# Issuing the next sequence's pages to compress ahead of this sequence's pages to attend to, in the same DMA queue

## The chip, the cores and the metric

The kernel runs on one core of a Trainium2 chip. The metric is the device time of one execution in microseconds; the median of several executions is compared. A profiled execution gives the trace: for each engine the start and the length of its instructions, what ended each wait, and what the DMA queues moved. Names in the trace: PE is the matrix engine (PEld its weight loads), DVE the vector engine, ACT the scalar engine, POOL the general engine, SP the engine that issues most DMAs here; SPq is SP's instruction queue.

## What is computed

One step of a two-layer decoder for a prompt of 512 tokens and, with the same weights, for 8 sample sequences of 4 new tokens, each with a past of 2048 tokens. Layer 0 is sparse attention, layer 1 a gated delta rule; each layer also has cross attention to 256 memory tokens, an output projection and a feed-forward block. The change touches layer 0 for the samples. Their past lies in pages of 128 tokens, 16 to a sequence, found through a page table:

```python
past = cache_nsa_kv[page_table].reshape((DB, past_len) + cache_nsa_kv.shape[2:])
...
kc = compress_blocks(kv_full[:, :, 0], pe_k, w1_k, w2_k)
vc = compress_blocks(kv_full[:, :, 1], pe_v, w1_v, w2_v)
...
o_cmp = jnp.einsum('bkgtn,bnkd->btkgd', p_cmp.astype(dt), vc)
...
top_s, top_i = lax.top_k(imp, min(SLC_TOPN, ns))
...
kb = kv_full[:, :, 2].reshape(B, ns, SLC_BLOCK, NSA_KV_HEADS, D).transpose(0, 3, 1, 2, 4)
vb = kv_full[:, :, 3].reshape(B, ns, SLC_BLOCK, NSA_KV_HEADS, D).transpose(0, 3, 1, 2, 4)
...
o = g[..., 0:1] * o_cmp + g[..., 1:2] * o_slc + g[..., 2:3] * o_win
```

The first two sets of rows are compressed (blocks of 32 tokens, stride 16, so 127 compressed rows), and the new tokens attend to them; sums of these probabilities choose 16 of 32 blocks, whose rows stand in the other two sets; a third attention goes over the last 512 tokens. So each sequence needs two halves of each of its 16 pages: the rows to compress and the rows to attend to.

## The kernel before, in words

Every engine has a program of its own, written out by hand; semaphores order them. All matmul weights stream through a ring of four buffers, loaded by SP. After the input projection of layer 0 comes the prompt's attention (24 units), then the samples' attention, one sequence after another, then the output projection and the rest.

**The samples on PE** (`pe_nsa_sample`). For sequence s = 0 to 7, in this order: `new_rows(s)`; `scores(s)`, which waits for the pages to attend to and for the window rows of s (semaphore `in_pages`; its matmuls are L942 to L946); then the compression of sequence s + 1 in four quarters of 16 matmuls (`compress`, L902), the first of which waits for the pages to compress of s + 1 (`in_cmp`), laid between `importance(s)`, `turn_window(s)` and `window_values(s)`; then `values(s)` (L974 to L986) and `compressed(s + 1)` (L911, L914). Sequence 0 is compressed during the prompt stage. Sequence 7 has nothing to compress after it.

**The samples on SP.** One in-order queue issues all loads of pages. `places(s)` reads 16 entries of the page table from the on-chip tile `page_table` into SP registers (`value_load`: each becomes a TENSOR_LOAD, a FUSED_REGOPS and a SEQ_ASSERT, all on L487). `pages(...)` then issues 16 DMAs of 128 KB (L492), each with its address from one register. Before, `sequence(s)` for s = 1 to 7 does, in order: read the 16 places once; wait until the compression that used the same buffer is done (`w1_used`); issue the 16 pages to compress; wait until the attention that used the other buffer is done (`prompt_done` for s = 1, `so_done` for s from 2); issue the 16 pages to attend to; issue the window rows, 512 KB (`window`, L512). Buffers are double: `page_cmp[s % 2]`, `page_kv[s % 2]`, `wcache[s % 2]`. For s = 1 the pages to compress are issued during the prompt stage, and SP then stands at `prompt_done` until the prompt's last unit.

After sequence 7 SP waits for `smax_ready` (a maximum of sequence 7 on DVE) and loads the next weights (L478).

Of the kernel before, what the change touches and what calls it, by code (L numbers as in the profile page):

```python
# [23 lines left out]
P = 128  # L24
D = 1024
KT = D // P
TP, NS, DT = 512, 8, 4
# [50 lines left out]
def view(ap, *shape):  # L78

    if len(shape) < 2:  # L80
        return ap
    names = "abcd"[:len(shape)]
    return ap.rearrange(f"p ({' '.join(names)}) -> p {' '.join(names)}", **dict(zip(names[1:], shape[1:])))
# [39 lines left out]
def build(nc, x_in, mem_in, w_in, common_in, prompt_in, sample_in, gdn_in, pages_in, win_in, mcache_in, conv_in,  # L123
          state_in, table_in, y_out, kv_out, win_out, conv_out_p, conv_out_s, state_out_p, state_out_s, mem_out):
    with ExitStack() as ctx:
# [10 lines left out]

        top = Arena(sbuf, 0, TOTAL)
        _, C = top.table(COMMON)
        common_ap = sbuf[:, 0:COMMON.size]
        xT = top.take(KT, TT_)  # L140
# [42 lines left out]
        page_kv, page_cmp = [[view(sbuf[:, lo:lo + 4096], NPAGE, 2 * P) for lo in (at, at + 8192)]  # L183
                             for at in (big0, big0 + 4096)]
# [137 lines left out]
        in_cmp = [sem(f"in_cmp{s}") for s in range(2)]  # L322
        in_pages = [sem(f"in_pages{s}") for s in range(2)]
# [105 lines left out]
        def read_out(U, which):  # L429

            signal, order = (act_read, BY_ACT) if which in BY_ACT[kinds[U]] else (dve_read, BY_DVE)
            return signal, sum(len(order[k]) for k in kinds[:U]) + order[kinds[U]].index(which) + 1
# [28 lines left out]
        @block.sync  # L461
        def _(sp):
            sp.dma_start(common_ap, common_in).then_inc(in_common, 16)
            sp.dma_start(memT, mem_in).then_inc(in_mem, 16)

            def panel(i):
                slot = i % 4
                if i >= 4:
                    f = free_at[i - 4]
                    if f == "w1":  # L470
                        sp.wait_ge(w1_used, NS)
                    elif f == "window":
                        sp.wait_ge(so_done, NS)
                        for b in range(2):
                            sp.wait_ge(win_stored[b], 16 * (NS // 2))
                    else:
                        sp.wait_ge(*f)
                sp.dma_start(ring[slot], w_in[src[i]]).then_inc(in_panel[slot], 16)  # L478

            panel(0)  # L480
            sp.dma_start(xT, x_in).then_inc(in_x, 16)
            for i in range(1, 4):
                panel(i)
            sp.dma_start(pages_sb[:, :], table_in).then_inc(in_table, 16)

            def places(s):
                return [sp.value_load(pages_sb[0:1, s * NPAGE + p:s * NPAGE + p + 1], min_val=0, max_val=NPHYS - 1)  # L487
                        for p in range(NPAGE)]

            def pages(s, at, to, cols, landed):  # L490
                for p in range(NPAGE):
                    sp.dma_start(to[s % 2][:, p, :],  # L492
                                 pages_in[bass.ds(at[p], 1), :, cols].rearrange("a p n -> (a p) n"))\
                        .then_inc(landed[s % 2], 16)

            def sequence(s):

                at = places(s)
                if s >= 3:
                    sp.wait_ge(w1_used, s - 1)  # L500
                pages(s, at, page_cmp, slice(0, 2 * P), in_cmp)
                if s == 1:
                    sp.wait_ge(prompt_done, 24)
                if s >= 2:
                    sp.wait_ge(so_done, s - 1)
                pages(s, at, page_kv, slice(2 * P, 4 * P), in_pages)
                if s >= 2:
                    sp.wait_ge(win_stored[s % 2], 16 * (s // 2))
                window(s)

            def window(s):
                sp.dma_start(wcache[s % 2], win_in[s]).then_inc(in_pages[s % 2], 16)  # L512

            for i in range(4, 14):
                panel(i)
                if i == 8:
                    sp.wait_ge(memn_ready, 2 * KT)
                    sp.wait_ge(mem_stored, 32)
                    sp.dma_start(mcache[0], mcache_in[0].rearrange("s p n -> p s n")).then_inc(in_mcache, 16)
                if i == 10:  # L520
                    sp.wait_ge(in_table, 16)
                    pages(0, places(0), page_cmp, slice(0, 2 * P), in_cmp)
            sp.wait_ge(prod_done, 7 * NSA_U)
            window(0)
            pages(0, places(0), page_kv, slice(2 * P, 4 * P), in_pages)
            sp.wait_ge(mix_mem, 5)
            sp.dma_start(prompt_ap, prompt_in).then_inc(in_prompt_t, 16)
            sp.wait_ge(w1_used, 1)
            sp.wait_ge(psum_ready, 2)
            sp.dma_start(sample_ap, sample_in).then_inc(in_sample_t, 16)  # L530
            for s in range(1, NS):
                sequence(s)
            for i in range(15, wbase["gdn_in"] + 14):
                if i == 15:
                    sp.wait_ge(smax_ready, NS)
                panel(i)
                if i == wbase["gdn_in"] + 3:
                    sp.wait_ge(prod_done, 7 * ubase["gdn_in"])
                    sp.wait_ge(*read_out(ubase["gdn_in"] - 1, "c21"))
                    sp.wait_ge(sq_used, KT + 2)  # L540
                    sp.dma_start(mkv[1], mem_out[1]).then_inc(in_mkv1, 16)
                    sp.dma_start(gdn_ap, gdn_in).then_inc(in_gdn_t, 16)
                    sp.dma_start(cbuf, conv_in).then_inc(in_conv, 16)
                    sp.dma_start(mcache[1], mcache_in[1].rearrange("s p n -> p s n")).then_inc(in_mcache, 16)
            for i in range(wbase["out1"], wbase["out1"] + 4):
                panel(i)
            for h in range(GH):
                if h == 0:
                    sp.wait_ge(conv_done, 20)
                    sp.wait_ge(mix_mem, 10)  # L550
                    sp.wait_ge(conv_stored, 32)
                if h == 1:
                    sp.wait_ge(prod_done, 7 * ubase["out1"])
                if h == 3:
                    sp.wait_ge(kq_done, 8)
                    sp.wait_ge(tr_ready, 8)
                sp.dma_start(sg[h], state_in[h].rearrange("p (a s) v -> p a s v", a=2)).then_inc(in_state[h], 16)
            for i in range(wbase["up1"], n_panels):
                panel(i)
            for k in range(KT):  # L560
                sp.wait_ge(h_ready, 2 * KT + k + 1)
                sp.dma_start(y_out[:, k, :], hT[:, k, :]).then_inc(y_stored, 16)
            sp.wait_ge(y_stored, 16 * KT)
# [652 lines left out]
        def lengths_by_token(pe):  # L1216
            pe.wait_ge(gat_ready, 2)
            for ci, (R, cols, _, _) in enumerate(CHUNKS):
                last = pe.transpose(bank(7)[0:R, 16 * ci:16 * ci + 2 * GH], gsq[0:2 * GH, 0, cols],
                                    ident[0:2 * GH, 0:2 * GH])  # L1220
            last.then_inc(pe_step, 1)
# [92 lines left out]
        def spread_prompt(pe, c):  # L1314
            pe.wait_ge(cn_rec, 1)
            if c >= 2:
                pe.wait_ge(cn_ready, c - 1)
            for ci, (R, cols, _, _) in enumerate(CHUNKS[0:4]):
                last = pe.matmul(bank(c % 2)[:, cols], rinv[:, ci, c:c + 1].to_broadcast([P, P]), ident,
                                 start=True, stop=True)  # L1320
            last.then_inc(cn_bc, 1)
# [1449 lines left out]
```

## Time and profile before

| What | Before |
|---|---|
| Median of 3 executions | 1997.31 us (1995.83 to 1998.23) |
| The profiled execution | 2001.48 us, span 1999.7 us |
| Busy over the span | PE 95%, DVE 52%, ACT 26%, POOL 2% |
| PE busy in 356 to 548 us (samples 0 to 6) | 178.42 of 192.00 us, granted clock 0.99 |
| DMA engines in the same stretch | share 0.60, 181 GB/s |
| PE busy in 548 to 575 us (sample 7) | 12.99 of 27.00 us, granted clock 0.68 |

Busy shares are of matmul instructions in flight, and SP has no busy time in such a table, because reading registers and issuing DMAs are not counted as busy. What SP does is read from its own rows: the chain of work that ended last, the waits, and the start times of its DMA instructions. The granted clock is given as a share of TensorE's full rate: 1.00 is 2.4 GHz and 0.50 is 1.2 GHz, and a value between is a mean over the stretch.

### The profile page before, as it was taken

The page shows a single profiled execution, that of the slowest core. Times are in us where ns is not written, and L with a number is a line of the kernel's source. Part 1 is how long each engine was busy: PE and PEld are TensorE (multiplying, and loading weights), DVE is VectorE, ACT ScalarE, POOL GpSimd, SP SyncE. Part 2 cuts the span into 40 slices and gives each one's busy share as a digit, 9 for nine tenths or more (in the row PEclk, how much of TensorE's full clock was granted, in tenths as well). Part 3 has the DMA queues.
Part 4 walks back from the last instruction along what each step waited for, and adds up shares of the span by engine and source line. Part 5 has one row for each costly group of instructions (what it writes and reads, how often), then busy time and mean ns, then how long its engine had stood idle before and what let it go on. Part 6 is the DMA issues. An engine that isn't in the chain of part 4 may idle for free.

```text
span 1999.7 us, 26775 instructions
## 1 busy us (share of the span) xinstructions
PE 1893.6 (95%) x10027; PEld 1522.5 (76%) x10027; DVE 1049.5 (52%) x2334; ACT 520.3 (26%) x1294; POOL 39.5 (2%) x48
## 2 busy tenths in 40 slices
PE   7999999998979999999989999899998999999997
PEld 6788555666758888888877787688876888888885
DVE  4441777655565444454446665456555544444444
ACT  2221777233312212100012523333341212210000
POOL 0000000000001000000010000000000000000001
PEclk9999999999989999999999999999998999999998
DMA  6532200566422222222233112100012122222211
GB/s 229 190 129 64 80 1 1 169 195 184 149 106 84 85 85 84 73 78 83 85 121 136 64 64 68 74 1 1 32 41 72 66 85 85 84 85 85 85 64 45
DMA packets 60801, 175.46 MB, mean 88 GB/s; under 512 B 6529, under 2 KB 39442, under 8 KB 47362
## 3 DMA queue, kind: packets, MB, share of 16 engines
q1 hardware_dynamic: 58050, 163.05, 24.4%
q0 software_dynamic: 2624, 10.70, 1.3%
q8 instruction: 81, 1.33, 0.3%
q14 instruction: 46, 0.38, 0.1%
HBM read 160.80 MB, written 12.93 MB: 87 GB/s over the span
## 4 chain that ended last, share of the span: by engine, by line
PE 82%; DVE 6%; SPq 5%; ACT 4%; issue 3%; DMA 1%; POOL 0%; DVEq 0%; POOLq 0%; ACTq 0%
PE psum L1818 58%; PE psum L1341 5%; SPq L492 3%; PE psum L758 2%; PE psum L902 2%; SPq L487 1%; PE psum L739 1%; ACT sbuf L802 1%; PE psum L721 1%; DVE sbuf L1677 1%; PE psum L1796 1%; PE psum L641 1%; PE psum L1899 1%; PE psum L1893 1%; PE psum L1931 1%
## 5 line engine op out<-in xcount | busy, mean ns | idle before, releaser
L1818 PE MATMUL psum<-sbuf 128*128 128x272 f32 x5152 | 1196.1, 393 | 4.5 <-ACT sbuf L2093 1.4
L1818 PEld LDWEIGHTS psum<-sbuf 128*128 128x128 f32 x5152 | 972.7, 190 | 215.6 <-issue 11.3
L1341 PE MATMUL psum<-sbuf 128*128 128x128 f32 (+3 forms) x1020 | 125.8, 279 | 12.4 <-DVE sbuf L1661 5.2
L1341 PEld LDWEIGHTS psum<-sbuf 128*128 128x128 f32 (+3 forms) x1020 | 118.7, 191 | 19.5 <-DVE sbuf L1661 6.0
L2043 ACT ACTIVATE sbuf<-sbuf 128x544 f32<-128x544 f32 x32 | 20.8, 651 | 396.9 <-DVE sbuf L2387 387.5
L902 PE MATMUL psum<-sbuf 128*128 128x256 f32 x448 | 106.7, 389 | 7.1 <-DMA sbuf<-in_pages 7.1
L2266 DVE TENSOR_TENSOR sbuf<-sbuf 128x512 f32<-128x512 f32 x92 | 63.4, 689 | 81.4 <-PE psum L1818 73.6
L902 PEld LDWEIGHTS psum<-sbuf 128*128 128x128 f32 x448 | 82.8, 190 | 24.0 <-DMA sbuf<-in_pages 8.1
L2270 DVE TENSOR_TENSOR sbuf<-sbuf 128x512 f32<-128x512 f32 x92 | 63.8, 693 | 52.2 <-PE psum L1818 50.5
L1520 ACT ACTIVATE sbuf<-psum 128x384 f32<-128x384 f32 (+2 forms) x84 | 40.2, 480 | 106.0 <-PE psum L1341 80.8
L2279 DVE TENSOR_TENSOR sbuf<-sbuf 128x512 f32<-128x512 f32 x92 | 63.1, 686 | 0.0
L2271 DVE TENSOR_TENSOR sbuf<-sbuf 128x512 f32<-128x512 f32 x92 | 63.1, 685 | 0.0
L2129 ACT ACTIVATE sbuf<-psum 128x272 f32<-128x272 f32 x32 | 12.8, 399 | 192.0 <-PE psum L1818 192.0
L2415 DVE SCALAR_TENSOR_TENSOR sbuf<-sbuf 128x1088 f32<-128x1088 f32 x32 | 41.4, 1293 | 36.7 <-ACT sbuf L2129 36.6
L802 ACT ACTIVATE sbuf<-sbuf 128x512 f32<-128x512 f32 (+3 forms) x96 | 52.4, 547 | 0.0
L758 PE MATMUL psum<-sbuf 128*64 128x128 f32 x480 | 41.4, 293 | 7.0 <-ACT sbuf L815 7.0
L851 DVE CUSTOM_DVE_ANT_0 sbuf<-psum,sbuf 128x512 f32<-128x512 f32 (+3 forms) x96 | 47.0, 548 | 0.2 <-issue 0.2
L2387 DVE TENSOR_TENSOR sbuf<-sbuf,psum 128x272 f32<-128x272 f32 x40 | 17.6, 439 | 55.8 <-PE psum L1818 55.8
L573 POOL TENSOR_TENSOR sbuf<-sbuf 128x544 f32<-128x544 f32 x24 | 27.9, 1164 | 949.9 <-ACT sbuf L2043 949.9
L2376 DVE TENSOR_TENSOR sbuf<-sbuf,psum 128x272 f32<-128x272 f32 x40 | 17.6, 439 | 52.9 <-PE psum L1818 52.9
L2374 DVE TENSOR_TENSOR sbuf<-sbuf,psum 128x272 f32<-128x272 f32 x40 | 17.5, 439 | 50.2 <-PE psum L1818 50.2
L739 PE MATMUL psum<-sbuf 128*128 128x128 f32 x240 | 38.7, 300 | 5.2 <-DVE sbuf L868 5.2
(390 smaller groups left out, 2026.9 us busy)
## 6 DMA issues: line engine op xcount, KB each, us to landing
sbuf<-in_w SPq DMA_DIRECT2D x100, 1024.0 KB, 4.9
sbuf<-in_pages SPq DMA_DIRECT2D x256, 128.0 KB, 2.4
sbuf<-in_mcache SPq DMA_DIRECT2D x2, 4096.0 KB, 15.4
sbuf<-in_win SPq DMA_DIRECT2D x8, 512.0 KB, 4.8
out_win_o<-sbuf POOLq DMA_DIRECT2D x8, 512.0 KB, 3.0
sbuf<-in_state SPq DMA_DIRECT2D x6, 512.0 KB, 5.7
out_state_s<-sbuf POOLq DMA_DIRECT2D x6, 512.0 KB, 3.1
sbuf<-in_x SPq DMA_DIRECT2D x1, 2176.0 KB, 11.9
```

Source lines behind the costliest of these rows:

```text
L492: sp.dma_start(to[s % 2][:, p, :], pages_in[bass.ds(at[p], 1), :, cols].rearrange("a p n -> (a p) n"))\
L739: last = pe.transpose(pt[:, P * r:P * (r + 1)], s_sb[n % 3][:, r, P * q:P * (q + 1)], ident)
L758: mm(o, vn[:, br, q, 64 * kv:64 * kv + 64], ptp[(groups(n) + q) % 3][:, 2 * br + kv, :], start=q == br == 0, stop=False)
L802: f(s_sb[n % 3][:, r, 0:nk], s_sb[n % 3][:, r, 0:nk], ACT.Exp, bias=st[:, r:r + 1], scale=-1.0, accum_out=st[:, 8 + r:9 + r])
L851: dve.tensor_tensor_reduce(s[:, r, 0:nk], bank(r)[:, 0:nk], PT["dist"][:, TP - nk:TP], slope(r % 2), -NEG, ALU.add, ALU.min, st[:, r:r + 1 ...
L902: last = mm(bank(6 + kind)[:, 2 * P * half:2 * P * (half + 1)], w1[kind][:, 8 * half + lp, :], page_cmp[s % 2][:, :, P * kind + 16 * lp:P ...
L1341: last = mm(bank(pair[x])[0:rows, width * (h - h0):width * (h - h0 + 1)], lhs(h), rhs(h), start=True, stop=True)
L1818: ins = mm(to, lhs(k), rhs(k), start=first and k == 0, stop=k == 3, skip_group_check=True)
L2266: tt(ws[0], w_[:, :, 0, P:2 * P], w_[:, :, 1, P:2 * P], ALU.add).then_inc(wsum_ready, 1)
L2270: tt(ws[1], ws[0], w_[:, :, 0, 0:P], ALU.subtract).then_inc(wsum_ready, 1)
L2271: tt(w_[:, :, 0, P:2 * P], w_[:, :, 0, 0:P], w_[:, :, 0, P:2 * P], ALU.subtract).then_inc(wsum_ready, 1)
L2279: tt(ws[2], w_[:, :, 1, 0:P], ws[1], ALU.subtract).then_inc(wsum_ready, 1)
```

## The change

The body of `sequence(s)` is split in two functions, and the loop calls them in another order: pages to compress of s + 1, then pages to attend to of s. Both functions call `places(s)`, each for itself, after their wait.

```diff
-            def sequence(s):
-
-                at = places(s)
+            def to_compress(s):
                 if s >= 3:
                     sp.wait_ge(w1_used, s - 1)
-                pages(s, at, page_cmp, slice(0, 2 * P), in_cmp)
+                pages(s, places(s), page_cmp, slice(0, 2 * P), in_cmp)
+
+            def to_attend(s):
                 if s == 1:
                     sp.wait_ge(prompt_done, 24)
                 if s >= 2:
                     sp.wait_ge(so_done, s - 1)
-                pages(s, at, page_kv, slice(2 * P, 4 * P), in_pages)
+                pages(s, places(s), page_kv, slice(2 * P, 4 * P), in_pages)
                 if s >= 2:
                     sp.wait_ge(win_stored[s % 2], 16 * (s // 2))
                 window(s)
...
+            to_compress(1)
             for s in range(1, NS):
-                sequence(s)
+                if s > 1 and s < NS - 1:
+                    to_compress(s + 1)
+                to_attend(s)
+                if s == 1:
+                    to_compress(2)
```

On SP, at the end of the prompt stage (sequence 1), the program before goes from the pages to compress straight to the wait for the prompt and the pages to attend to:

```order
L492 ISA
L492 DMA sbuf<-in_pages 128x256
L492 ISA [waits prompt_done]
L492 DMA sbuf<-in_pages 128x256
...
L512 DMA sbuf<-in_win 128x1024
L487 TENSOR_LOAD page_table
```

The program of the change reads the 16 places a second time, behind that wait:

```order
L492 DMA sbuf<-in_pages 128x256
L487 TENSOR_LOAD page_table [waits prompt_done]
L487 ISA x2
...
L492 ISA
L492 DMA sbuf<-in_pages 128x256
...
L512 DMA sbuf<-in_win 128x1024
L487 TENSOR_LOAD page_table
```

Sixteen pairs of rows (a TENSOR_LOAD and "ISA x2") have come between the wait and the first page to attend to.

On SP, later, from the window rows of one sequence to those of the next. Before, one reading of the table serves both sets of pages (here sequence 3: pages to compress after `w1_used`, pages to attend to after `so_done`):

```order
L512 DMA sbuf<-in_win 128x1024 [waits win_stored0]
L487 TENSOR_LOAD page_table
L487 ISA x2
...
L492 ISA [waits w1_used]
L492 DMA sbuf<-in_pages 128x256
...
L492 ISA [waits so_done]
L492 DMA sbuf<-in_pages 128x256
...
L512 DMA sbuf<-in_win 128x1024 [waits win_stored1]
```

In the change (here pages to compress of sequence 4, then pages to attend to of sequence 3) each set has a reading of its own, and both waits stand on its first TENSOR_LOAD:

```order
L512 DMA sbuf<-in_win 128x1024 [waits win_stored0]
L487 TENSOR_LOAD page_table [waits w1_used]
L487 ISA x2
...
L492 ISA
L492 DMA sbuf<-in_pages 128x256
...
L487 TENSOR_LOAD page_table [waits so_done]
L487 ISA x2
...
L492 ISA
L492 DMA sbuf<-in_pages 128x256
...
L512 DMA sbuf<-in_win 128x1024 [waits win_stored1]
```

What moved: the pages to compress went ahead by one sequence in the queue, and a second reading stands between the two sets. Over the program SP has 112 TENSOR_LOADs more (832 rows become 1056 in the list without waits). The other engines' programs are the same.

## Rows read from the trace of the kernel before

**Rows 1.** Chain of work that ended last, 354 to 404 us: shares by line.
```profile
by line: SPq L492 46.2%; SPq L487 29.9%; issue 21.2%; SPq L512 1.7%; PE psum L761 0.8%; DVE sbuf L874 0.6%
```

**Rows 2.** Waits of PE, 355 to 548 us: us in total, times, longest.
```profile
PE psum L902 <- DMA sbuf<-in_pages: 7.1, 4, 2.7
PE psum L983 <- ACT sbuf L1074: 2.4, 4, 0.6
```

**Rows 3.** SP's own waits, 200 to 356 us.
```profile
SPq L492 <- DVE sbuf L874: 138.4, 1, 138.4
```

**Rows 4.** SP's own waits, 355 to 570 us.
```profile
SPq L478 <- DVE sbuf L1168: 34.6, 1, 34.6
```

**Rows 5.** Timeline of SP, 195 to 600 us: start, length, what.
```profile
363.59 0.43 SPq L512 DMA_DIRECT2D sbuf<-in_win  x1
373.53 18.29 SPq L492 DMA_DIRECT2D sbuf<-in_pages  x32
391.87 0.43 SPq L512 DMA_DIRECT2D sbuf<-in_win  x1
401.77 18.03 SPq L492 DMA_DIRECT2D sbuf<-in_pages  x32
419.84 0.43 SPq L512 DMA_DIRECT2D sbuf<-in_win  x1
429.69 17.27 SPq L492 DMA_DIRECT2D sbuf<-in_pages  x32
447.00 0.43 SPq L512 DMA_DIRECT2D sbuf<-in_win  x1
457.24 17.34 SPq L492 DMA_DIRECT2D sbuf<-in_pages  x32
474.63 0.43 SPq L512 DMA_DIRECT2D sbuf<-in_win  x1
484.99 17.44 SPq L492 DMA_DIRECT2D sbuf<-in_pages  x32
502.48 0.43 SPq L512 DMA_DIRECT2D sbuf<-in_win  x1
512.71 16.65 SPq L492 DMA_DIRECT2D sbuf<-in_pages  x32
529.41 0.42 SPq L512 DMA_DIRECT2D sbuf<-in_win  x1
```

**Rows 6.** Timeline of PE, 345 to 600 us; idle time before it in brackets.
```profile
382.20 1.94 PE L942 MATMUL psum<-sbuf 128*64 128x512 f32 x8
385.37 3.75 PE L902 MATMUL psum<-sbuf 128*128 128x256 f32 x16
...
408.43 1.95 PE L942 MATMUL psum<-sbuf 128*64 128x512 f32 x8
...
440.69 3.75 PE L902 MATMUL psum<-sbuf 128*128 128x256 f32 x16 [2.06 <-DMA sbuf<-in_pages]
...
496.97 5.42 PE L902 MATMUL psum<-sbuf 128*128 128x256 f32 x16 [2.68 <-DMA sbuf<-in_pages]
...
521.44 1.94 PE L942 MATMUL psum<-sbuf 128*64 128x512 f32 x8
...
547.69 1.94 PE L942 MATMUL psum<-sbuf 128*64 128x512 f32 x8
```

**Rows 7.** SP instructions of L487, 195 to 600 us: ns min/median/max.
```profile
L487 SPq TENSOR_LOAD <-page_table x112: 260/267/1339, 197.8 to 512.0; - x112
L487 SPq FUSED_REGOPS  x112: 147/147/159, 198.1 to 512.3; - x112
L487 SPq SEQ_ASSERT  x112: 18/18/18, 198.3 to 512.5; - x112
```

**Rows 8.** DMAs of the window rows, whole run: time to landing.
```profile
DMA to landing us min/median/max: 3.6/4.8/5.1
```

**Rows 9.** DMAs of pages, whole run (L492): time to landing.
```profile
DMA to landing us min/median/max: 2.0/2.4/4.0
```

**Rows 10.** Busy us of PE, PEld, DVE, ACT, POOL; granted clock; DMA share, GB/s.
```profile
497.00:500.40 3.40, 3.40 (x10) 2.79 (x11) 3.18 (x13) 0.50 (x2) 0.00 (x0) 0.64 0.85 231
```

## Prediction

> **What bounds the kernel now.** PE is busy 95% of the span, but the change touches only the stretch in which the samples attend, 356 to 575 us, so I read that stretch alone. First the chain of work that ended last, from 354 to 404 us: nearly all of it runs through SP's queue, 46.2% page DMAs, 29.9% page-table reads, 21.2% small steps between them [rows 1]. So here SP ends last, not PE. Second, SP's own waits, to see whether it is held up by somebody. It waits once for the prompt's last unit [rows 3], and after that for nothing until 34.6 us behind the last window DMA, for sequence 7's maximum [rows 4]. In between it never stops for a free buffer: it issues as fast as it can and is still late. Third, SP's timeline gives its rate [rows 5]: from the first page of sequence 2 (373.53) to that of sequence 7 (512.71) is 139.18 us, 27.8 us per sequence. Fourth, PE's rate where it waits for no DMA: scores to scores is 26.23 us (382.20 to 408.43) and 26.25 us (521.44 to 547.69) [rows 6]. SP needs 27.8 where PE needs 26.2. The difference comes out as four waits of PE at the first matmul of a compression, 7.1 us together [rows 2], and 1.7 us in which the 16 matmuls behind the longest of them, 2.68 us, took 5.42 instead of 3.75 us [rows 6] at a lower granted clock, 0.64 on the mean of 497.0 to 500.4 us [rows 10].
>
> One SP sequence has three parts [rows 5]. From the end of a window issue to the first page issue, the reading of 16 places: 9.51, 9.47, 9.42, 9.81, 9.93, 9.80 us, mean L = 9.66. The 32 page issues: mean of the six stretches 17.50 us, so 8.75 per 16. The window issue: 0.43. Together 27.6.
>
> **The change part by part.** *Order.* Counting SP's sets of 16 pages from the start of the sample stage: before, PE can compress s + 1 when set 2s + 1 has landed (pages to attend to of s come one set earlier). After, the pages to attend to of s are themselves set 2s + 1 for s from 2 to 6, and the pages to compress of s + 1 one earlier. Neither order lets PE pass with fewer sets. The order only moves the wait from the compression to the scores, which stand 3.17 us earlier in PE's program (382.20 to 385.37 [rows 6]) and need the window rows too, whose landing takes 4.8 us from issue [rows 8] against 2.4 for pages [rows 9].
>
> *Second reading.* Each of the seven sequences now reads its 16 places twice, 112 reads more. All seven new readings stand behind the prompt's end: the first is behind the wait for `prompt_done`, where SP used to have its registers filled already. What does a reading cost? The instructions alone are 16 x (267 + 147 + 18) ns = 6.9 us [rows 7]; start to start, with the steps between, it is L = 9.66. I take L, because it is the same code in the same queue right behind the same DMAs. Lower bound 6.9 (if all time between instructions were to vanish); upper bound 10.7, one more of the longest read, 1339 ns [rows 7], per set. Nothing covers it: SP is in order and, as shown, never waits in this stretch. A gain from reading is excluded, since nothing is removed: 16 places x 7 sequences are still read for the first set.
>
> *New waits.* The wait for the buffer of the pages to compress of s + 1 now stands ahead of the pages to attend to of s, and these would be held up by it. It is satisfied at the end of the compression of s - 1. By the times below that is (s = 3) about 412 us, and SP arrives at about 429; later sequences have some 10 us or more in hand too. Price nothing; without that cover it would be added to the scores.
>
> *Sum.* SP stays issue-bound, so its times simply add up. The window issue of sequence 1 goes from 363.59 to 373.25 and lands at 378.1, before PE's scores at 382.20: free, 4 us in hand. The pages to compress of sequence 2 are then issued 383.3 to 392.1 and land at 394.0; PE wants them at 385.37 and waits 8.6. From sequence 2 on a pair of sets costs 27.6 + 9.66 = 37.3 us. The window issue of sequence 7 goes from 529.41 to 529.41 + 7 x 9.66 = 597.0, that of sequence 6 is half a pair earlier, 597.0 - (0.43 + 9.66 + 8.75) = 578.2; going back by 37.3 each, that of sequence 2 is at 429.0. So the scores of 2 to 6 start at 433.8, 471.1, 508.4, 545.7, 583.0. PE is ready about 9 us before each, 37.3 - 26.2 - 1.7. The 1.7 is the lower clock after the standstill, once per sequence as after the 2.68 us wait; it is covered by SP except in the last lap: from scores 6, nothing holds sequence 7 (its window lands at 601.8), so its scores start at 583.0 + 26.2 + 1.7 = 610.9 instead of 547.69 [rows 6]. That is +63.2 us; as a formula 6 L + 5.2. The old waits of 7.1 + 1.7 are inside it: they are swallowed by the new ones. Behind that point nothing changes: sequence 7 has no compression, and SP, free at 597.4, still waits for its maximum, 628 by then.
>
> The profiled execution took 2001.48 us, 4.2 above the median of 1997.31; I add the difference to both: 2064.7 with the profile, 2060.5 in the median.
>
> **The rivals.** *A, the clock stays low.* The forecast charges one short spell per standstill. Row: after 2.68 us of idle, 16 matmuls lost 1.7 us, and the next sequence was back to 26.25 us [rows 6, 10]. If the ~9 us standstills kept the clock at 1.2 GHz through a whole sequence, its four compression quarters of 3.75 us would double: at least 26.2 + 15.0 = 41.2 us, more than SP's 37.3, and PE would set the pace. Scores 7 would start at or after 433.8 + 5 x 41.2 = 639.8, +92, median about 2089. It decides when the loss per sequence passes 11.1 us. Against it: once work was dense the rate came back within one group. The Trainium skill (TensorE: Matmul & The Clock Gate, section "HAM oscillation") describes this: a loop whose idle gap drops the clock starts every burst at half rate. By that rule each lap starts slow, with which the row agrees; that a whole burst stays slow holds there for bursts far shorter than these.
>
> *B, the second reading is hidden.* If it cost SP nothing, L = 0 in the formula and no long standstill: 5.2 - 1.7 = +3.5, 2000.8, within what a measurement can tell. For it: nothing but that reads are no DMA. Against it: 29.9% of the chain is these reads [rows 1], one behind the other.
>
> *C, faster: the waits go.* The Trainium skill (Perfetto Trace Analysis, section "Optimization Strategy") advises to find what the gap's semaphore waits for and to start that dependency sooner, and this is what the edit does: the wait named by PE [rows 2] is for just these pages. By the rule the 7.1 and the 1.7 us go, 1988.5. As a mechanism it needs SP to become faster than PE: 2 L + 17.50 + 0.43 below 26.2, so L below 4.1 us, 0.26 per place. The TENSOR_LOAD alone takes 0.267 [rows 7]. That speaks against it strongly.
>
> **How the numbers follow.** Forecast 0.90, A 0.04, B 0.03, C 0.03. The predicted time is the forecast's, 2060.5. Its own bounds: L = 6.9 gives 46.6, median 2044; L = 10.7 gives 69.4, 2066.7; a second slow spell in the last lap adds 1.7, landing between 3.6 and 5.1 us [rows 8] moves it by -1.2 to +0.3. I give 2044 to 2070, which leaves out the rivals. 0.2%, 4.0 us, is about what this measurement can tell from no change: slower 0.94 (forecast and A), same 0.03 (B), faster 0.03 (C).
>
> **What would show it.** In the profile after: TENSOR_LOADs of L487 up by 112; from the end of a window issue to the next about 36.8 us instead of 27.2; no PE wait at L902 except before the compression of sequence 2 (about 8.6 us); PE waits for DMA at L942 for sequences 2 to 6, about 15 us first and 9 to 11 each later; SP still with no waits on `so_done` or `w1_used`; the first L942 of sequence 7 near 611 us. Wrong if SP's lap stays near 28 us (B or C), if L942 to L942 is over 40 us (A), or if SP shows waits for buffers, which I priced at nothing.

## The result and the profile after

| | Before | With the change |
|---|---|---|
| Median | 1997.38 us (1995.83 to 1998.23) | 2058.29 us (2054.95 to 2060.23) |
| Profiled execution | 2001.48 us | 2058.86 us |
| Ratio | | 1.0304, interval 1.0286 to 1.0322 |

The change makes the kernel 60.9 us slower; 63.2 was forecast, and 2058.29 stands against 2060.5.

The first thing to read is SP's own queue. Its waits after the prompt's end, 355 to 640 us (total, times, longest):

```profile
SPq L487 <- DVE sbuf L879: 140.4, 1, 140.4
SPq L478 <- DVE sbuf L1173: 30.1, 1, 30.1
```

The wait for the prompt now stands on a register load (L487) instead of on the first page [rows 3]. Behind it SP waits for nothing until sequence 7's maximum, as before [rows 4]: neither `so_done` nor `w1_used` ever held it. It is still issuing as fast as it can. The register loads of the whole run (ns min/median/max; before, 144 in the whole run, 112 of them in [rows 7]):

```profile
L487 SPq TENSOR_LOAD <-page_table x256: 260/266/961, 86.3 to 582.7; - x128
```

112 more, at the same price each. SP's timeline from 195 to 640 us (start, length):

```profile
373.25 0.43 SPq L512 DMA_DIRECT2D sbuf<-in_win  x1
383.52 43.59 SPq L492 DMA_DIRECT2D sbuf<-in_pages  x48
427.15 0.43 SPq L512 DMA_DIRECT2D sbuf<-in_win  x1
437.50 26.87 SPq L492 DMA_DIRECT2D sbuf<-in_pages  x32
464.41 0.43 SPq L512 DMA_DIRECT2D sbuf<-in_win  x1
...
573.11 0.43 SPq L512 DMA_DIRECT2D sbuf<-in_win  x1
583.40 8.75 SPq L492 DMA_DIRECT2D sbuf<-in_pages  x16
592.20 0.43 SPq L512 DMA_DIRECT2D sbuf<-in_win  x1
```

Against [rows 5] two things differ. The stretches of 32 pages take 25.7 to 27.0 us where they took 16.7 to 18.3: a second reading lies in the middle. And a lap, window to window, is (573.11 - 427.15) / 4 = 36.5 us where it was (529.41 - 363.59) / 6 = 27.6. So each second reading costs 8.85 us of SP's time.

What PE waits for, 355 to 612 us:

```profile
PE psum L947 <- issue: 44.3, 5, 10.8
PE psum L907 <- DMA sbuf<-in_pages: 6.9, 1, 6.9
```

Of the four waits at the compression [rows 2] one is left, for sequence 2; five new ones stand at the scores (L947, which was L942). The view puts them down to "issue", although they are waits for DMAs: the scores wait for 16 pages and the window rows on one semaphore, and the view names no releaser for them. The start times tell it. PE's timeline, 354 to 640 us:

```profile
384.72 1.95 PE L947 MATMUL psum<-sbuf 128*64 128x512 f32 x8
...
394.85 6.68 PE L907 MATMUL psum<-sbuf 128*128 128x256 f32 x16 [6.89 <-DMA sbuf<-in_pages]
...
431.50 3.66 PE L947 MATMUL psum<-sbuf 128*64 128x512 f32 x8 [10.85 <-issue]
...
436.38 3.75 PE L907 MATMUL psum<-sbuf 128*128 128x256 f32 x16
...
469.00 3.68 PE L947 MATMUL psum<-sbuf 128*64 128x512 f32 x8 [9.50 <-issue]
...
577.75 3.68 PE L947 MATMUL psum<-sbuf 128*64 128x512 f32 x8 [8.73 <-issue]
...
605.93 1.95 PE L947 MATMUL psum<-sbuf 128*64 128x512 f32 x8
```

Each of the five restarts comes 3.8 to 4.6 us after a window issue (427.15 to 431.50, 464.41 to 469.00, 573.11 to 577.75), and that is the time to landing of these window rows. The row of the first of them (L512, 427 to 428 us):

```profile
DMA to landing us min/median/max: 4.3/4.3/4.3
```

In all five laps the scores start 0.1 us after this landing. The scores of sequence 7 start at 605.93 instead of 547.69 [rows 6], 58.2 us later; the two profiled executions differ by 57.4. The whole loss is made in this stretch.

### The profile page after: what moved, and what is told of

Same layout as the page of the kernel before. It is cut to its first block, busy times and chain, and to the rows that moved or that the text cites. A ratio compares the mean times of both kernels' runs of the same rounds, so it can differ in the third digit from the quotient of the medians.

```text
span 2057.0 us, 27111 instructions
## 1 busy us (share of the span) xinstructions
PE 1906.9 (93%) x10027; PEld 1526.3 (74%) x10027; DVE 1048.8 (51%) x2334; ACT 520.2 (25%) x1294; POOL 39.4 (2%) x48
## 4 chain that ended last, share of the span: by engine, by line
PE 80%; DVE 8%; issue 5%; ACT 4%; SPq 1%; DMA 0%; POOL 0%; DVEq 0%; ACTq 0%; POOLq 0%
PE psum L1823 56%; PE psum L1346 5%; PE psum L763 2%; PE psum L744 1%; PE psum L947 1%; PE psum L726 1%; PE psum L1801 1%; PE psum L907 1%; ACT sbuf L807 1%; DVE sbuf L1682 1%; SPq L487 1%; PE psum L646 1%; PE psum L1904 1%; PE psum L1898 1%; PE psum L1936 1%
## 5 line engine op out<-in xcount | busy, mean ns | idle before, releaser
L947 PE MATMUL psum<-sbuf 128*64 128x512 f32 x64 | 25.1, 925 | 44.3 <-issue 44.3
L2392 DVE TENSOR_TENSOR sbuf<-sbuf,psum 128x272 f32<-128x272 f32 x40 | 17.5, 438 | 55.8 <-PE psum L1823 55.8
L947 PEld LDWEIGHTS psum<-sbuf 128*64 128x64 f32 x64 | 6.0, 196 | 53.2 <-issue 53.0
```

Of the source, the lines that this page charges most:

```text
L947: mm(bank(b)[ROWS * half:ROWS * (half + 1), :], qb, pg[:, j:j + 4, 0:P], start=True, stop=True)
```

## The experiments

Seven kernels were made, with the order (old, new), the readings (once, twice), the price of a reading and the queue varied one by one; the kernel before was traced twice more. The median of before beside them was 1997.9 us in the first set and 1997.8 in the second.

**1. The new order with one reading.**

```diff
             def to_compress(s):
+                at[s] = places(s)
                 if s >= 3:
                     sp.wait_ge(w1_used, s - 1)
-                pages(s, places(s), page_cmp, slice(0, 2 * P), in_cmp)
+                pages(s, at[s], page_cmp, slice(0, 2 * P), in_cmp)
...
-                pages(s, places(s), page_kv, slice(2 * P, 4 * P), in_pages)
+                pages(s, at.pop(s), page_kv, slice(2 * P, 4 * P), in_pages)
```

> The order of the change, but the 16 places of a sequence are read once and kept in registers for both sets of pages. Theory (the loss is the second reading, in a queue that is the bound; the order itself moves the wait from the compression to the scores and costs 3 to 6 us): one lap of SP back to about 27.7 us, PE waits of 1 to 3 us at the scores, none at the compressions from sequence 3 on, 2000 to 2003 us. Rival (the order itself makes the loss, because the pages to attend to come late): near 2058 us. Rival (the order does what it says once nothing is added): the 7.1 and 1.7 us of waits go, about 1988 us.

Measured: 2002.47 us, ratio to before 1.0020, interval 1.0011 to 1.0029. Its PE waits, 355 to 548 us, and two rows of SP's timeline:

```profile
PE psum L950 <- issue: 5.4, 3, 4.4
```

```profile
409.27 0.43 SPq L515 DMA_DIRECT2D sbuf<-in_win  x1
...
518.34 0.43 SPq L515 DMA_DIRECT2D sbuf<-in_win  x1
```

Between these two rows lie four laps, so a lap is back to 27.3 us on the mean (single ones take 26.6 to 28.1), and 55.8 of the 60.4 us over before are gone, though the order is that of the change. The order alone costs 4.5 us, and the waits stand at the scores (L950 here), as the count of sets said: moved, not removed. They are 4.4, 0.3 and 0.7 us long, more uneven than the 1 to 3 us expected.

**2. The old order with two readings.**

```diff
                 pages(s, at, page_cmp, slice(0, 2 * P), in_cmp)
...
-                pages(s, at, page_kv, slice(2 * P, 4 * P), in_pages)
+                pages(s, places(s), page_kv, slice(2 * P, 4 * P), in_pages)
```

> The order of before, with a second reading of the 16 places between the pages to compress and the pages to attend to. Theory (second reading): one lap of SP about 36.5 us as with the change, the waits stand at the compressions (about 9 us each), the scores of sequence 7 near 600 us, 2047 to 2052 us, some 6 to 10 us under the change. Rival (the order makes the loss): near 1997 us.

Measured: 2053.30 us, ratio 1.0278, interval 1.0263 to 1.0294. Waits of PE, 355 to 612 us, and SP's timeline:

```profile
PE psum L902 <- DMA sbuf<-in_pages: 47.4, 6, 8.6
```

```profile
408.36 0.43 SPq L512 DMA_DIRECT2D sbuf<-in_win  x1
...
589.25 0.43 SPq L512 DMA_DIRECT2D sbuf<-in_win  x1
```

Five laps in 180.89 us, 36.2 each. Nearly the whole loss without any change of order, now as six waits at the compressions. It came 1 us above the range given, and 5 us under the change, where 6 to 10 were expected. With experiment 1 the four corners are there: once and old 1997.9, once and new 2002.5, twice and old 2053.3, twice and new 2058.3. The second reading costs 55 to 56 us in either order, the order 4.5 to 5 with either reading; they add.

**3. The old order with a cheaper reading.** The range check of each place is left out (two of the three instructions of L487).

```diff
-                return [sp.value_load(pages_sb[0:1, s * NPAGE + p:s * NPAGE + p + 1], min_val=0, max_val=NPHYS - 1)
+                return [nc.values_load(pages_sb[0:1, s * NPAGE + p:s * NPAGE + p + 1], engines=[sp.engine],
+                                       min_val=0, max_val=NPHYS - 1,
+                                       skip_runtime_bounds_check_because='a permutation of the pages')
```

> The kernel before with the range check of each place left out, so that of the three instructions per place only the register load should stay. Theory (SP's issue is the bound of the stretch): reading 16 places goes from 9.7 to about 5.3 us, one lap of SP to about 23 us, under the 26.2 us of PE; all four waits at the compressions go, 1987 to 1990 us. Rival (the pages' transfers or their landing are the bound, SP is only late with them): waits stay, 1995 to 1998 us.

Measured: 1993.27 us, ratio 0.9979, interval 0.9970 to 0.9988. SP's timeline and its waits, 355 to 560 us:

```profile
388.66 0.42 SPq L514 DMA_DIRECT2D sbuf<-in_win  x1
393.95 20.88 SPq L494 DMA_DIRECT2D sbuf<-in_pages  x32
```

```profile
SPq L478 <- DVE sbuf L1170: 36.2, 1, 36.2
SPq L494 <- PE psum L988: 19.9, 6, 3.7
```

A reading now takes 393.95 - 389.08 = 4.9 us, and for the first time SP waits for PE (L988, the last matmul of `values`): six times, 19.9 us. All PE waits for pages are gone; PE's laps, scores to scores, are 26.23 us from the second on. So the mechanism held, but the gain, 4 to 5 us, is half of what was expected. Experiment 8 says why.

**4. The change with the cheaper reading**, the same edit on the kernel with the change.

> The kernel with the change, range check left out, places read twice. Theory: a reading of about 5.3 us, one lap of SP 2 x 5.3 + 17.9 = 28.5 us, still a little over PE's 26.2, the scores of sequence 7 near 557 us, 2004 to 2010 us: most of the loss goes though both readings and the order stay. Rival (the order makes the loss): 2050 us or more.

Measured: 2005.19 us, ratio 1.0037, interval 1.0025 to 1.0049, inside the range. Of PE's waits, 355 to 548 us, and two rows of SP's timeline, four laps apart:

```profile
PE psum L949 <- issue: 6.7, 4, 3.2
```

```profile
409.00 0.43 SPq L514 DMA_DIRECT2D sbuf<-in_win  x1
...
520.19 0.42 SPq L514 DMA_DIRECT2D sbuf<-in_win  x1
```

With order and both readings as in the change, 53 of 61 us go when a reading costs half. A lap takes 27.8 us. Within the order of the change, laps of 27.3 us (experiment 1), 27.8 and 36.5 (the change) go with 2002.5, 2005.2 and 2058.3 us: the time follows the length of SP's lap, not the number of readings. Between the orders, 4.5 to 5 us remain at a like lap.

**5. The new order, one cheaper reading**: the edits of 1 and 3 together.

> The order of the change, places read once, range check left out: SP's lap is under PE's. Theory (the order matters only while SP is the bound): no PE waits for pages, the same time as the order of before without the check, which took 1993.3 us: 1992 to 1995 us. Rival (the order of the change is worth something of its own, its pages to compress being early): 1985 to 1990 us. Rival (its order costs also here, because the scores wait for pages to attend to): 1996 to 1999 us with waits at the scores.

Measured: 1993.09 us, ratio 0.9975, interval 0.9964 to 0.9985, the same as experiment 3. PE's laps are 26.23 to 26.25 us from the second on. With SP faster than PE neither order makes PE wait, and neither is worth anything.

**6. Two queues.** The pages to attend to and the window rows move to POOL's queue, with a reading of their own there; the range check stays. (Of sequence 2 the pages to compress then need the wait for the prompt's end for themselves.)

```diff
+            def to_attend(s):
+                at = [pool.value_load(pages_sb[0:1, s * NPAGE + p:s * NPAGE + p + 1], min_val=0, max_val=NPHYS - 1)
+                      for p in range(NPAGE)]
...
+                for p in range(NPAGE):
+                    pool.dma_start(page_kv[s % 2][:, p, :],
+                                   pages_in[bass.ds(at[p], 1), :, slice(2 * P, 4 * P)].rearrange("a p n -> (a p) n"))\
+                        .then_inc(in_pages[s % 2], 16)
...
             for s in range(NS):
+                if s + 1 < NS:
+                    to_attend(s + 1)
                 pool.wait_ge(in_pages[s % 2], 16 * (NPAGE + 1) * (s // 2 + 1))
```

> The order of before, range check kept, but the pages to attend to and the window rows are read and issued by POOL's queue, the pages to compress by SP's. Theory (one in-order queue's issue is the bound): SP's lap falls to about 18.5 us of work; if POOL reads and issues 16 pages in under 26.2 us, no PE waits remain, 1992 to 1995 us. Rival (POOL issues a page slower than SP, over 1 us each): the scores wait on POOL, each lap over 26.2 us, 2000 us or more. Rival (transfers are the bound): no change, 1996 to 2000 us.

Measured: 1993.56 us, ratio 0.9976, interval 0.9967 to 0.9985. POOL's timeline, 80 to 600 us, and SP's waits, 355 to 640 us:

```profile
382.57 9.50 POOL L578 DMA_DIRECT2D sbuf<-in_pages  x16 [16.62 <-PE psum L995]
...
408.77 9.54 POOL L578 DMA_DIRECT2D sbuf<-in_pages  x16 [15.63 <-PE psum L995]
```

```profile
SPq L492 <- PE psum L911: 32.8, 5, 7.7
```

Here the places are read twice for each sequence, checked, and the kernel is faster than before: the second reading lies in POOL's 15.6 us of waiting. What made it cost 55 us was the queue it was put in. Together with experiment 3, where all pages stay in SP's queue, this rules out the transfers as the bound: the same bytes arrive, and PE waits for none of them.

**7. The change, with the second reading of sequence 1 ahead of the wait for the prompt.**

```diff
             def to_attend(s):
+                at = places(s) if s == 1 else None
                 if s == 1:
                     sp.wait_ge(prompt_done, 24)
...
-                pages(s, places(s), page_kv, slice(2 * P, 4 * P), in_pages)
+                pages(s, at or places(s), page_kv, slice(2 * P, 4 * P), in_pages)
```

> The change as it is, but the second reading of sequence 1 stands ahead of the wait for the prompt's end, where SP idles. Theory (every reading behind the prompt's end counts in full, because the queue never catches up): the whole later schedule of SP is one reading earlier, 8.5 to 9.5 us under the change, 2048 to 2051 us. Rival (this reading was hidden, since the window rows of sequence 1 landed some 4 us before PE's scores wanted them): 2057 to 2060 us.

Measured: 2048.16 us, ratio 1.0252, interval 1.0238 to 1.0266, so 10 us under the change. The step had a cover of its own, since the window rows of sequence 1 landed some 7 us before PE asked for them, and yet moving it away saves a whole reading. In a queue that never catches up, local cover is worth nothing: each piece of work in it is paid by the end.

**8 and 9. The kernel before, traced twice more.**

> The kernel before once more, for a second trace. The three versions without PE waits won 4 to 5 us by their medians, where the first trace of before has 7.1 us of waits and 1.7 us of clock loss. Theory (that first trace, 2001.48 us, was a late one among executions of 1994.4 to 2001.2 us, and the waits are what varies): a trace of about 1997 us with 3 to 6 us of waits at the compressions and no or one slow group. Rival (the waits are always near 8.8 us and the versions lose 4 us somewhere else): again 7 us or more of waits at 1997 us.

> The same kernel a third time, with the same expectation: the total and the waits at the compressions move together from trace to trace.

Measured: 1996.43 and 1996.86 us. Their waits of PE, 345 to 548 us, the first and the second trace:

```profile
PE psum L902 <- DMA sbuf<-in_pages: 4.2, 3, 2.5
```

```profile
PE psum L902 <- DMA sbuf<-in_pages: 2.9, 2, 1.7
```

Against 7.1 us in four waits [rows 2]. In these traces the scores of 0 and 7 lie 188.7 and 187.6 us apart, 191.5 in the first trace; in experiment 3 it is 183.4. What experiment 3 can win from such an execution is thus 4 to 5 us, which is what it won. Not all of it is waiting for pages. In the last trace the lap from the scores of 0 is long with no wait for a page, because the matmuls at its start ran slowly:

```profile
356.23 3.51 PE L942 MATMUL psum<-sbuf 128*64 128x512 f32 x8
383.79 1.95 PE L942 MATMUL psum<-sbuf 128*64 128x512 f32 x8
```

That lap takes 27.56 us against 26.00 in experiment 3. So pages cost 2.6 us in this trace, and 5.3 in the one before it, each with the slow matmuls behind a wait. The slow start is also in the traces of experiments 5 and 6, which by their medians won as much as experiment 3; what brings it about was not tried. The first trace of before was of a longer execution than most, and its waits were taken for the usual ones. SP's laps moved with the total from the first trace to the other two, 27.6 against 27.5 and 27.3 us. Between those two, 0.4 us apart in total, the waits went the other way, so two single traces bear the expectation out only in the main. In the last, SP itself waited once for a buffer, 0.9 us: in the kernel before, SP is the bound by a thin margin, 27.3 to 27.6 us a lap against PE's 26.2.

## Why the prediction held, point by point

**What bounds the stretch.** Right, and shown by experiments 1 to 4 and 6, which change what SP's queue has to do: the time moved with SP's lap, until PE's own 26.2 us was reached.

**The order.** Right. Put at +3.5 us with a free reading (rival B's figure); experiment 1 gives 4.5, its interval 2.2 to 5.8 us. When SP is not the bound it is worth nothing (experiment 5).

**The second reading.** Right in kind, too large in size. The term was 6 L with L = 9.66 us, the time from the end of a window issue to the next page. Behind a window issue it is still that (383.52 - 373.68 = 9.84). But a second reading added only 8.85 to a lap, 0.8 less, and the trace of the change shows where most of it lies. The second reading stands behind pages, not behind a window issue (two rows of SP's timeline, cut at the reading; windows 383 to 400.5 and 400.5 to 410 us):

```profile
383.52 8.10 SPq L492 DMA_DIRECT2D sbuf<-in_pages  x16
400.61 9.28 SPq L492 DMA_DIRECT2D sbuf<-in_pages  x16
```

From 391.62 to 400.61 are 8.99 us, 9.13 on the mean of six such places. Of these 0.21 was there before the change, as the step from one page to the next (8.75 / 16, less 0.33 for the issue itself): 8.9 are new. The 0.5 us between 9.13 and 9.66 lies in one or two long register loads. The loads of one reading behind pages and of one behind a window issue (391.6 to 400.3 and 427.5 to 437.2 us; ns min/median/max):

```profile
L487 SPq TENSOR_LOAD <-page_table x16: 262/266/273, 391.7 to 399.9; - x16
L487 SPq TENSOR_LOAD <-page_table x16: 261/267/856, 427.6 to 436.8; - x16
```

In both traces, before and with the change, each of the six readings behind a window issue has one load of 0.70 to 0.87 us or two of 0.51 to 0.54, and by them takes 0.5 to 0.6 us more than 16 loads of 0.267; of the six behind pages none has a load over 0.28. So the same code in the same queue does not cost the same in another place. Six times 0.8 is about the 5 us by which the scores of sequence 7 came sooner than forecast (605.93, not 610.9).

**The base.** The increment was worked out against a trace of 2001.48 us and added to the median. The waits in it that the change swallows were larger than in a common execution, so the increment for the medians is some 3.5 us larger than between the two traces (60.9 against 57.4). The two errors have opposite signs; that the median came within 2.2 us is partly luck.

**The first window, the new waits.** Right: the window rows of sequence 1 were on time, and SP waited for no buffer. But "free" was true only of PE's wait at that place; experiment 7 shows that the reading itself was not free, and the formula had it in.

**The wait for the pages of sequence 2.** 6.9 us, forecast 8.6; at the scores 10.85, 9.50, 7.38, 7.86 and 8.73, forecast about 15 and then 9 to 11. The first of these came out smaller at both ends: PE was ready at 420.65, later than forecast (417 to 419), since the compression before began at 394.85, not 394.0, and its first group took 6.68 us, 2.9 more than at full clock where 1.7 was charged; and the window rows released it at 431.50, not 433.8.

**Rival A, the clock stays low.** It did not. Granted clock in two stretches after a restart, with the change (busy us of PE, PEld, DVE, ACT, POOL; clock; DMA):

```profile
431.50:436.40 4.90, 4.90 (x17) 1.76 (x17) 0.00 (x0) 0.00 (x0) 0.53 (x1) 0.64 0.27 109
436.40:440.40 4.00, 4.00 (x19) 3.19 (x18) 3.60 (x16) 1.31 (x4) 0.00 (x0) 1.00 0.38 108
```

After 10.85 us of standstill the scores ran mostly at 1.2 GHz and the first compression group (436.38, 3.75 us) at 2.4 GHz again. Every lap pays this, but only at its start. The Trainium skill (TensorE: Matmul & The Clock Gate, section "HAM oscillation") says of a loop with idle gaps that each burst starts at the lower clock; the trace agrees, with 3.36 to 3.68 us for the scores after each standstill against 1.95. The lap from the scores of 6 to those of 7, where SP holds nothing up, took 28.18 us against 26.25 [rows 6]: 1.9, forecast 1.7.

**Rivals B and C.** The reading was not hidden (experiment 2), and the waits that the change was to end went only where SP's lap fell under 26.2 us (experiments 3, 5, 6). That is the point that C named; its gain, 8.8 us, was really 4 to 5. The Trainium skill (Perfetto Trace Analysis, section "Optimization Strategy") advises to make the awaited work start sooner. The new order does this for the pages to compress at the price of the pages to attend to, and alone it cost 4.5 us (experiment 1); experiments 3 and 6 made room for both to start sooner, and gained.

## What to carry to other kernels

Where a wait is for a DMA, look first whether the issuing queue ever waits itself. Here it did not, and it was the bound: reordering its work moved the wait, what was added to it was paid in full, and only less work or a second queue helped. When code that shares a loaded value is split in two, count what each half now loads again. And take a second trace before a wait of a few microseconds is priced as a gain.

## What was not expected of the hardware

Of the 0.55 us that one range-checked read of a place takes on SP, 0.25 is the check: without it 16 reads behind a window issue take 4.9 us instead of 9.7. POOL, with addresses from registers as well, issues a page every 0.60 us (9.54 us for 16), where SP needs 0.55 (8.75 for 16). Executions of the kernel before spread from 1994.4 to 2001.5 us, and their traces differ in which lap of SP came late: a register load of 0.27 us took 1.3 at its longest [rows 7], a page issue of 0.33 took up to 1.5 in the first trace and 1.9 in the second. What delays these, and why a reading behind a window issue has one or two long loads and a reading behind pages none, was not tried.
